# Seven block products instead of eight for pairs of gate and up steps in three feed-forward stages

**Profile.** How to read it: one execution, slowest core, us unless ns; L and a number is a source line. 1 busy time by engine, 2 the same in 40 slices (tenths; PEclk the granted TensorE clock), 3 DMA queues, 4 the chain that set the end, 5 groups by cost and what they waited for, 6 DMA issues and landing times.

```text
span 1325.8 us, 16993 instructions
## 1 busy us (share of the span) xinstructions
PE 1308.9 (99%) x7120; PEld 1099.9 (83%) x7120; DVE 766.9 (58%) x975; ACT 696.6 (53%) x938; POOL 5.6 (0%) x13
## 2 busy tenths in 40 slices
PE   7999999999999999999999999999999999999998
PEld 6888888888988888888787888888888898888887
DVE  5545547877567444465353457655444798755543
ACT  6544448776555444474543367645444757644442
POOL 0000000000000000000000000000000000000000
PEclk9999999999999999999999999999999999999999
DMA  8555545432156555545444531467555334455551
GB/s 341 196 185 172 187 156 191 147 111 96 50 219 252 191 190 191 189 160 192 145 170 154 182 129 65 162 219 270 190 190 190 131 138 145 178 190 185 186 186 60
DMA packets 35004, 228.07 MB, mean 172 GB/s; under 512 B 3884, under 2 KB 6188, under 8 KB 8560
## 3 DMA queue, kind: packets, MB, share of 16 engines
q1 hardware_dynamic: 32784, 218.30, 46.4%
q0 software_dynamic: 1008, 6.04, 1.2%
q10 hardware_dynamic: 1136, 2.66, 0.5%
HBM read 225.92 MB, written 2.11 MB: 172 GB/s over the span
## 4 chain that ended last, share of the span: by engine, by line
PE 95%; ACT 2%; DVE 2%; issue 1%; DMA 0%; SPq 0%; ACTq 0%; DVEq 0%
PE ps L2005 25%; PE ps L2007 25%; PE ps L2006 25%; PE ps L1920 7%; PE ps L2096 2%; PE ps L1931 1%; PE ps L2038 1%; PE ps L2046 1%; PE ps L2051 1%; PE ps L2061 1%; PE ps L400 1%; PE ps L402 1%; PE ps L401 1%; ACT w_hi_part L456 1%; PE ps L1978 1%
## 5 line engine op out<-in xcount | busy, mean ns | idle before, releaser
L1203 DVE TENSOR_TENSOR w_lo_part<-w_raw,w_hi_part 128x2048 fp32r<-128x2048 f32 (+1 forms) x208 | 472.2, 2272 | 372.4 <-ACT w_hi_part L456 372.3
L456 ACT ACTIVATE w_hi_part<-w_raw 128x2048 fp32r<-128x2048 f32 (+1 forms) x207 | 392.8, 1898 | 336.6 <-PE ps L2007 327.9
L2005 PE MATMUL ps<-w_hi_part,x_hi 128*128 128x512 f32 (+1 forms) x1040 | 406.4, 391 | 0.8 <-DVE w_lo_part L1203 0.5
L2007 PE MATMUL ps<-w_hi_part,x_lo 128*128 128x512 f32 (+1 forms) x1040 | 398.7, 383 | 0.0
L2006 PE MATMUL ps<-w_lo_part,x_hi 128*128 128x512 f32 (+1 forms) x1040 | 397.9, 383 | 0.0
L2007 PEld LDWEIGHTS ps<-w_hi_part,x_lo 128*128 128x128 f32 x1040 | 195.4, 188 | 39.1
L2005 PEld LDWEIGHTS ps<-w_hi_part,x_hi 128*128 128x128 f32 x1040 | 195.6, 188 | 36.8 <-DVE w_lo_part L1203 0.7
L2006 PEld LDWEIGHTS ps<-w_lo_part,x_hi 128*128 128x128 f32 x1040 | 195.8, 188 | 35.9
L2005 PE MATMUL ps<-w_hi_part,h_hi_part 128*128 128x512 f32 x464 | 185.6, 400 | 0.0
L2007 PE MATMUL ps<-w_hi_part,h_lo_part 128*128 128x512 f32 x464 | 181.3, 391 | 0.0
L2006 PE MATMUL ps<-w_lo_part,h_hi_part 128*128 128x512 f32 x464 | 180.6, 389 | 0.0
(11 more groups left out here) (396 smaller groups left out, 1022.7 us busy)
## 6 DMA issues: line engine op xcount, KB each, us to landing
w_raw<-in_tiles SPq DMA_DIRECT2D x203, 1024.0 KB, 4.8
w_raw<-in_tiles SPq DMA_DIRECT2D x3, 512.0 KB, 6.0
arena<-in_w_ukv POOLq DMA_DIRECT2D x1, 1536.0 KB, 11.9
arena<-in_w_dkv POOLq DMA_DIRECT2D x1, 1280.0 KB, 6.4
w_raw<-in_tiles SPq DMA_DIRECT2D x2, 536.0 KB, 3.9
x_res<-in_x SPq DMA_DIRECT2D x4, 256.0 KB, 5.2
arena<-in_mem ACTq DMA_DIRECT2D x1, 1024.0 KB, 5.1
bias_rows<-bias_line POOLq DMA_DIRECT2D x1, 1024.0 KB, 8.5
```

What stands on the lines that cost most here:

```text
L456: nc.scalar.activation(WH[:, n % RING, 0:w], RAW[:, n % RING, 0:w], ACT.Copy).then_inc(S["w_hi"], 1)
L1203: nc.vector.tensor_tensor(WL[:, n % RING, 0:w], RAW[:, n % RING, 0:w], WH[:, n % RING, 0:w], ALU.subtract).then_inc(S["w_split"], 1)
L2005: nc.tensor.matmul(o, a_hi, w_hi, start=start, stop=False, skip_group_check=True)
L2007: return nc.tensor.matmul(o, a_lo, w_hi, start=False, stop=stop, skip_group_check=True)
```

**Starting point.**

- median of 3 runs: 1329.26 us (1327.36, 1329.26, 1332.72)
- span of the profiled execution: 1325.8 us
- TensorE matmul busy: 1308.9 us (99%), 7120 instructions
- VectorE busy: 766.9 us (58%)
- ScalarE busy: 696.6 us (53%)
- GpSimd busy: 5.6 us (0%)
- chain that ended last: TensorE 95%, ScalarE 2%, VectorE 2%
- granted TensorE clock, by 40 slices: 9 tenths or more throughout
- transfers: 228.07 MB, mean 172 GB/s

**Reference program.**

```python
def swiglu(x, w_gu, w_down):
    gate, up = jnp.split(x @ w_gu, 2, axis=-1)
    return (jax.nn.silu(gate) * up) @ w_down
...
x = x + 0.5 * swiglu(rms_norm(x, ffn2_norm[l]), ffn2_w_gu[l], ffn2_w_down[l])
```

**Patch.** Two gate and up steps s and s+1 (s = 3, 6, 9) of ffn1, ffn3 and ffn4 are taken as one product of 2 x 2 blocks: two token blocks by two halves of the features, times two halves of the features by two steps. Seven products of 4 x 3 matmuls replace the eight, in Strassen's manner (m1, m2, m6, m7, p5, m4, p3). The sums of blocks of x are made once a stage. Of the four sums of weight tiles in a pair, two (T8F and PB[1]) are made by GpSimd's transfers, one plain and one that adds onto it, and two by VectorE (t2, t4). Seven tiles are split for a pair instead of four. ScalarE copies three partial results out of PSUM (snap), and VectorE combines them (c11, c22, c12). Side loads and small preparations move to other places.

```diff
+PAIRED = ("ffn1", "ffn3", "ffn4")
+PAIR_STEPS = (3, 6, 9)
...
+def paired_order():
+    order = [("g0", 0), ("g1", 0), ("g0", 1), ("g1", 1), ("d", 0), ("g0", 2), ("g1", 2), ("d", 1)]
+    order += [("m1", 3), ("m2", 3), ("m6", 3), ("d", 2), ("m7", 3), ("p5", 3), ("m4", 3), ("p3", 3), ("g0", 5), ("g1", 5), ("d", 3)]
+    order += [("m1", 6), ("m2", 6), ("m6", 6), ("d", 4), ("m7", 6), ("p5", 6), ("d", 5), ("m4", 6), ("p3", 6), ("g0", 8), ("g1", 8), ("d", 6)]
+    order += [("m1", 9), ("m2", 9), ("m6", 9), ("d", 7), ("m7", 9), ("p5", 9), ("m4", 9), ("p3", 9), ("d", 8), ("d", 9), ("d", 10)]
+    return order
...
+        AF = area(S_AT + TILE, 4, 4, P)
...
+        PB = [area(S_AT + 2 * TILE + k * TILE, TILE) for k in range(4)]
...
+        S_OF = {"m6": 0, "m7": 1, "p3": 2, "p5": 3}
...
+            def pair_load(name, s, k):
+                t = stored0[name] + stored_at(("g0", "g0", "g1", "g1")[k], (s, s + 1, s + 1, s)[k])
+                sp.dma_start(PB[k], d["tiles"][t, :, :]).then_inc(q_loaded[k], 16)
...
+            def later_loads(kind, name, s):
+                if kind == "g1":
+                    sp.wait_ge(S["sums"], sum_no[name, "t4", s - 3])
+                    pair_load(name, s, 0)
+                else:
+                    sp.wait_ge(S["w_split"], unit_of[name, "m4", s - 3] + 1)
+                    pair_load(name, s, 3)
+                    sp.wait_ge(S["w_split"], unit_of[name, "p3", s - 3] + 1)
+                    pair_load(name, s, 2)
...
+            def pair_ready(name, kind, s):
+                if kind in ("p5", "m7"):
+                    act.wait_ge(S["t_added"], 32 * pair_no(name, s) + (16 if kind == "p5" else 32))
+                elif kind in ("m6", "m4"):
+                    act.wait_ge(S["sums"], sum_no[name, {"m6": "t2", "m4": "t4"}[kind], s])
+                else:
+                    act.wait_ge(q_loaded[{"m1": 0, "p3": 2, "m2": 3}[kind]], 16 * (pair_no(name, s) + 1))
...
+                def x_blocks():
+                    act.wait_ge(S["act_ready"], 4 * version[name] + 4)
+                    for half in range(2):
+                        for k in range(4):
+                            last = nc.scalar.activation(AF[:, 2 * half:2 * half + 2, k, :], PS[:, half:4:2, k * P:(k + 1) * P],
+                                                        ACT.Copy, scale=gain(name, 4 * half + k))
+                    last.then_inc(S["x_blocks"], 1)
+                def s_hi():
+                    act.wait_ge(S["sums"], sum_no[name, "s", 0])
+                    nc.scalar.activation(SH[:, :, :, :], AF, ACT.Copy).then_inc(S["x_blocks"], 1)
...
+                def snap(dst, kind, s):
+                    act.wait_ge(S["tile_used"], at(kind, s) + 1)
+                    nc.scalar.activation(dst, bank(4), ACT.Copy).then_inc(S["snap"], 1)
+                def gate_of(block, s, which, tb):
+                    act.wait_ge(S["sums"], sum_no[name, which, s])
+                    nc.scalar.activation(block[:, 0:CW], block[:, 0:CW], ACT.Silu, scale=RSV[:, tb:tb + 1]).then_inc(S["sg_ready"], 1)
...
+                w_hi(at("m1", 6))
+                hidden_hi(3)
+                gate_of(U2F, 3, "c12", 0)
+                gate(5, 0)
+                w_hi(at("m2", 6))
+                hidden_hi(4)
+                gate(5, 1)
+                hidden_hi(5)
+                w_hi(at("m6", 6))
+                snap(M1F, "m1", 6)
+                w_hi(at("d", 4))
+                w_hi(at("m7", 6))
+                w_hi(at("p5", 6))
+                snap(U2F, "m6", 6)
+                w_hi(at("d", 5))
+                gate_of(M1F, 6, "c11", 0)
+                w_hi(at("m4", 6))
+                snap(U3F, "m7", 6)
+                w_hi(at("p3", 6))
...
+                def s_sums():
+                    dve.wait_ge(S["x_blocks"], 2 * PAIRED.index(name) + 1)
+                    link(nc.vector.tensor_tensor(AF[:, 3], AF[:, 1], AF[:, 3], ALU.subtract))
+                    link(nc.vector.tensor_tensor(AF[:, 1], AF[:, 0], AF[:, 1], ALU.subtract))
+                    link(nc.vector.tensor_tensor(AF[:, 0], AF[:, 3], AF[:, 0], ALU.subtract))
+                    nc.vector.tensor_tensor(AF[:, 2], AF[:, 2], AF[:, 0], ALU.add).then_inc(S["sums"], 1)
+                def s_lo():
+                    dve.wait_ge(S["x_blocks"], 2 * PAIRED.index(name) + 2)
+                    nc.vector.tensor_tensor(SL[:, :, :, :], AF, SH[:, :, :, :], ALU.subtract).then_inc(S["sums"], 1)
+                def q_ready(s, k):
+                    dve.wait_ge(q_loaded[k], 16 * (pair_no(name, s) + 1))
+                def t2(s):
+                    q_ready(s, 2)
+                    dve.wait_ge(S["w_split"], at("m1", s) + 1)
+                    dve.wait_ge(S["t_added"], 32 * pair_no(name, s) + 16)
+                    nc.vector.tensor_tensor(PB[0], T8F, PB[2], ALU.add).then_inc(S["sums"], 1)
+                def t4(s):
+                    q_ready(s, 3)
+                    dve.wait_ge(S["w_split"], at("m2", s) + 1)
+                    dve.wait_ge(S["sums"], sum_no[name, "t2", s])
+                    nc.vector.tensor_tensor(PB[3], PB[0], PB[3], ALU.add).then_inc(S["sums"], 1)
+                def c11(s):
+                    dve.wait_ge(S["snap"], 3 * pair_no(name, s) + 1)
+                    dve.wait_ge(S["tile_used"], at("m2", s) + 1)
+                    nc.vector.tensor_tensor(M1F, M1F, bank(5), ALU.add).then_inc(S["sums"], 1)
+                def c22(s):
+                    dve.wait_ge(S["snap"], 3 * pair_no(name, s) + 3)
+                    dve.wait_ge(S["tile_used"], at("p5", s) + 1)
+                    nc.vector.tensor_tensor(U3F, bank(7), U3F, ALU.subtract).then_inc(S["sums"], 1)
+                def c12(s):
+                    dve.wait_ge(S["tile_used"], at("p3", s) + 1)
+                    nc.vector.tensor_tensor(U2F, bank(7), U2F, ALU.subtract).then_inc(S["sums"], 1)
...
+                w_lo(at("m1", 6))
+                plain_hidden(5, 0)
+                t2(6)
+                hidden_lo(4)
+                plain_hidden(5, 1)
+                w_lo(at("m2", 6))
+                w_lo(at("m6", 6))
+                w_lo(at("d", 4))
+                t4(6)
+                w_lo(at("m7", 6))
+                c11(6)
+                w_lo(at("p5", 6))
+                hidden_lo(5)
+                w_lo(at("d", 5))
+                w_lo(at("m4", 6))
+                w_lo(at("p3", 6))
+                c22(6)
+                w_lo(at("g0", 8))
+                hidden(6, 1, bank(4)[:, CW:], SG[:, 1, :])
+                c12(6)
...
+                def product(kind, s, b, a_hi, a_lo, start, stop):
+                    n = at(kind, s)
+                    tile_ready(n)
+                    for k in range(4):
+                        c = slice(k * 512, (k + 1) * 512)
+                        last = matmul3_tok(bank(b), a_hi[:, k, :], a_lo[:, k, :], WH[:, n % RING, c], WL[:, n % RING, c],
+                                           start and k == 0, stop and k == 3)
+                    last.then_inc(S["tile_used"], 1)
+                def s_product(kind, s, b, start, stop):
+                    product(kind, s, b, SH[:, S_OF[kind]], SL[:, S_OF[kind]], start, stop)
+                def x_product(kind, s, b, tb, half, start, stop):
+                    k, t = slice(4 * half, 4 * half + 4), slice(tb * P, (tb + 1) * P)
+                    product(kind, s, b, XH[:, k, t], XL[:, k, t], start, stop)
...
+                def pair_of_steps(s):
+                    pe.wait_ge(S["h_raw"], hiddens_to(f, s - 1, 0))
+                    x_product("m1", s, 4, 0, 0, True, False)
+                    pe.wait_ge(S["h_raw"], hiddens_to(f, s - 1, 1))
+                    x_product("m2", s, 5, 0, 1, True, True)
+                    pe.wait_ge(S["snap"], 3 * pair_no(name, s) + 1)
+                    pe.wait_ge(S["sums"], sum_no[name, "s_lo", 0])
+                    s_product("m6", s, 4, False, False)
+                    down_step(s - 1 if s == PAIR_STEPS[0] else s - 2)
+                    pe.wait_ge(S["snap"], 3 * pair_no(name, s) + 2)
+                    s_product("m7", s, 4, False, False)
+                    if s > PAIR_STEPS[0]:
+                        pe.wait_ge(S["sums"], sum_no[name, "c12", s - 3])
+                    s_product("p5", s, 7, True, False)
+                    if s == PAIR_STEPS[1]:
+                        down_step(s - 1)
+                    pe.wait_ge(S["snap"], 3 * pair_no(name, s) + 3)
+                    x_product("m4", s, 4, 1, 1, False, True)
+                    pe.wait_ge(S["sums"], sum_no[name, "c22", s])
+                    s_product("p3", s, 7, False, True)
...
+                    for s in PAIR_STEPS[:-1]:
+                        pair_of_steps(s)
+                        plain_gate_up(s + 2, 0)
+                        turn_pair(s)
+                        plain_gate_up(s + 2, 1)
+                        turn_pair(s + 1)
+                        down_step(s)
+                        turn_pair(s + 2)
```

(304 more changed lines are left out.)

165 lines of the change are left out of this document (119 added, 46 removed).

**Outcome.** New time over old: 0.9842, so faster.

The kernel with the change takes 1308.05 us (median of 4 runs, 1306.96 to 1312.76), the kernel before beside it 1330.59 us (median of 4, 1327.36 to 1332.72): a ratio of 0.9842, 95% interval 0.9817 to 0.9867. It is faster by 22.5 us in the medians, 1.6%.

What follows compares the result with a forecast made beforehand. The prediction took TensorE to bound the changed stages, with the added work beside it. From 1329.3 us it took off 24.5 for removed matmuls and added 4.5 for waits on VectorE: 1309 us, range 1301 to 1327.

Steps and rivals of the forecast that it cites:

- The prediction's main term, 24.5 us: Gate and up pairs: 84 matmuls instead of 96 save TensorE 2.72 us in each of nine pairs, 24.5 us.
- the one that gave back 4.5 us: In the pairs, some products wait a few tenths of a us for VectorE: 0.5 us a pair, 4.5 us in all.
- VectorE is tight in a pair: In a pair, TensorE's 108 matmuls take 24.5 us against VectorE's 22.9 us of splits and sums, plus combinations of products.
- the open price: Adding transfers may land later than plain 1 MB ones (4.8 us); a pair's four run one after another over some 45 us.
- the feared kernel of 1365 us: Late adding transfers hold VectorE, then TensorE, 4 us beyond each pair's saving: about 1365 us; slower overall was given 0.08.

**Why the prediction was right, and which step of it missed.**

The main cause: TensorE has no gaps in the changed stages, so what counts is the number of its matmuls. A pair of gate and up steps now has 84 matmuls of 512 columns in place of 96; twelve take 2.72 us, nine pairs 24.5 us. With one of the seven products taken twice, and so with the old number of matmuls beside all the added work, each stage went from 178.8 to 187.0 us, back by three times 2.72, and the kernel to 1333.8 us. The prediction's main term, 24.5 us, was of the right kind and size.

Forecast were 1309 us; measured were 1308.05 us. The trace gives 20.6 us over the three stages, the medians differ by 22.5 us. The rest goes with TensorE's granted clock, whose mean differed a little from run to run (0.996 to 0.999 in the four of the changed kernel): at 0.999 the changed kernel took 1306.96 and 1307.06 us and the kernel before, in six of 16 later runs (median of all 1327.47), 1327.12 to 1327.29, 20.2 us more. "Faster" had been given 0.81, and the interval of the ratio (0.9817 to 0.9867) lies below 1. If only a gain of 2% or more is called faster, the result is "the same", which had been given 0.11; the forecast itself, 1309 us, is 1.5% under 1329.3.

The step that missed is the one that gave back 4.5 us: products would wait a few tenths of a us for VectorE, 0.5 us a pair. They do not: no wait of TensorE is listed in any of the three changed stages, and TensorE is busy for all 178.8 us of each. What is given back is 24.5 - 20.6 = 3.9 us, 1.3 us a stage, and it comes from another place. The matmuls whose stationary operand is a sum of blocks (S) run at 0.70 us for three against 0.68 us for the others: 48 triples in a stage x 0.02 = 1.0 us. With the arena, in which the S blocks lie, moved by 96 bytes they ran at 0.68 us, a stage took 177.8 us in place of 178.8, and the kernel 1305.27 us. So 1.0 of the 1.3 us is where the S blocks start; the last 0.3 us a stage was not isolated. That the total agreed to 1 us is partly luck: a term of the right size stood for the wrong cause.

That VectorE is tight in a pair was right, and it bears more than the prediction said. In the changed kernel VectorE works without idle time from 485.44 to 495.5 us in the second pair, and the split of one product there ends 1.68 us before TensorE starts that product. With two more sums of 2.29 us on VectorE in each pair, in place of the two adding transfers, the same product had to wait 0.52 us for its split, TensorE waited for VectorE's low parts up to 1.8 us at a time, and the kernel took 1325.8 us. With the sums at those places in VectorE's order 2.3 us of the 20.6 remain; so the transfers that add carry most of the gain, as far as tried.

The adding transfers were the open price: a 1 MB plain transfer landed in 4.8 us before, and one that adds was thought to take perhaps longer, without holding anything. (The 6.4 to 11.9 us that the prediction put beside it for GpSimd's transfers were those of 1.25 and 1.5 MB, not of 1 MB.) It lands in 12.3 us in the median where it fills T8F, against 5.5 us for the plain one ahead of it, and in 8.3 us where it fills PB[1], against 10.6 us for the plain one there. No wait of TensorE came of it, so the feared kernel of 1365 us, with VectorE's queue held 4 us beyond the saving in each pair, did not come about. The Trainium skill ("DMA: Bandwidth & Descriptors", section "SWDGE vs HWDGE vs iDMA") says that a transfer which accumulates element by element has to be issued by GpSimd; the trace agrees as far as it goes: the adding ones are all in GpSimd's queue, at about 0.87 us of GpSimd each.

**What to carry to other kernels.**

Where an engine has no gaps and its instructions run at a steady pace, price a change by how many of them it removes, and then ask of the other engines not whether their busy share allows the added work but how long before its use each operand is ready: here VectorE's 37 us of idle time in a stage (178.8 - 141.7) did not take in 14 us of sums (six of 2.29 us) without making the stage 6.1 us longer. Sums of operands that come from memory anyway can be made by transfers that add, if they are asked for early enough; here they took 8 to 13 us to land. When a new operand is used in many matmuls, look at its matmuls' pace beside that of the old ones, and at where it starts in memory.

**What the runs showed of the hardware that was not expected.**

- A matmul's pace depends on where its stationary block starts. The S blocks began at byte 176,416 of a partition by the program's allocation, 32 past a multiple of 64, and those of x at 106,624, a multiple of 128. Three matmuls of 512 columns took 0.70 us with S and 0.68 us with x; shifted by 96 bytes, to a multiple of 128, S too took 0.68 us. Whether a multiple of 64 would do was not tried. The Trainium skill ("SBUF — State Buffer", section "Operand start alignment") asks for a start at a multiple of the element's size, 4 bytes for fp32; all three starts meet that, and the pace differs by 3% all the same.
- A transfer that adds 1 MB onto T8F took 12.3 us to land (10.2 to 13.3), a plain one into T8F 5.5 us (5.0 to 10.2). Into PB[1] an adding one took 8.3 us (7.9 to 9.8) and a plain one 10.6 us (5.9 to 16.2): in the first changed stage 5.9 us where the adding one into T8F had landed before it was issued, 15.0 and 10.6 us where it was issued 3.2 and 8.0 us behind that one. Other transfers ran at the same time, and what the adding itself costs was not isolated.
- In the profiled execution of the changed kernel the mean granted clock was 0.83 over 10 us and 0.77 over 15 us of the mixer, a mix of its two levels (1.2 and 2.4 GHz), after stretches at 1.00 in which TensorE was as busy (56.77 of 58.40 us ahead of the first, 58.11 of 60.00 us ahead of the second). In the profile of the kernel before the same part of the program was at 1.00 throughout. This execution of the changed kernel was the slowest of its four (1312.76 us).
